# Mixture-of-experts output: weighted rows added into a token table by the scatter DMA

## What was changed

- The router's one-hot matmul now carries three columns for each slot in place of two: the token number plus one, and the slot's routing weight as a high and a low part. The weights land in `SLOTW`.
- The copy of Y out of PSUM on ScalarE multiplies each row by its weight (`scale=WC`); GpSimd puts the tile's column of weights in `WC`, one tile ahead.
- The scatter adds (`compute_op=ALU.add`) into `acc`, one row for each token, where it stored to `ys`, one row for each pair. An empty slot adds its row, weighted with zero, to one of 128 spare rows behind the 512, where it was out of bounds. So every scatter writes 128 rows.
- `acc` is filled with zeros by one DMA (640 rows) ahead of the loop.
- The tail reads 512 rows of `acc` straight into `AC2`; the weighing on ScalarE and the three multiply-adds for each group of tokens on VectorE are gone.

```diff
--- before.py
+++ after.py
...
@@ -95,7 +95,7 @@
           w_gate_up, b_gate_up, w_down, b_down, g_final, onehot, masks, out):
     band_dram = nc.dram_tensor("band_dram", (12, P, BAND), F32, kind="Internal").ap()
     h2_dram = nc.dram_tensor("h2_dram", (T, D), F32, kind="Internal").ap()
-    ys = nc.dram_tensor("ys", (T * TOPK, D), F32, kind="Internal").ap()
+    acc = nc.dram_tensor("acc", (T + P, D), F32, kind="Internal").ap()
 
     ctx = ExitStack()
     with ctx:
@@ -151,11 +151,13 @@
         SG = at("SG", 184, [P, 512])
         AC = at("AC", 186, [P, 2, 512])
         TOKF = at("TOKF", 190, [P, 2, 48])
+        SLOTW = at("SLOTW", 190.625, [P, 48])
+        SPARE = at("SPARE", 190.8125, [P, 1])
+        WC = at("WC", 190.84375, [P, 1])
         TOKC = at("TOKC", 190.5, [P, 2], I32)
         ROWC = at("ROWC", 190.53125, [P, 2], I32)
         SEL = at("SEL", 192, [64, P], F32R)
         TOKV = at("TOKV", 192.5, [P, NT * TOPK])
-        ROWV = at("ROWV", 192.5625, [P, NT * TOPK])
         TILEV = at("TILEV", 192.625, [P, 48])
         IOTA = at("IOTA", 193, [P, P])
         ID2 = at("ID2", 193.5, [64, E])
@@ -201,15 +203,17 @@
         IOTA48 = RT[0:1, 15, 64:112]
         TT = RT[0:1, 17:29, :].rearrange("p b n -> p (b n)").rearrange("p (i e) -> p i e", e=E)
 
-        GR = at("GR", 16, [P, NT, TOPK, D])
-
-        PAST = at("PAST", 0, [P, NT * TOPK, 48])
-        INT = at("INT", 3, [P, NT * TOPK, 48])
-        WHO = at("WHO", 6, [P, NT * TOPK, 2, 48], F32R)
+        ZERO = at("ZERO", 16, [P, D])
+
+        PAST = at("PAST", 96, [P, NT * TOPK, 48])
+        INT = at("INT", 99, [P, NT * TOPK, 48])
+        WTS = at("WTS", 102, [P, NT * TOPK, 48])
+        WHO = at("WHO", 0, [P, NT * TOPK, 3, 48], F32R)
         SLOTS = at("SLOTS", 112, [P, NT * TOPK, P], F32R)
         TA = at("TA", 12, [P, NT * TOPK])
         MA = at("MA", 12.0625, [P, NT * TOPK])
         EMPTY = at("EMPTY", 12.125, [P, 48])
+        EROW = at("EROW", 12.3125, [P, 48])
         AC2 = at("AC2", 96, [P, NT, D])
         GF = at("GF", 112, [P, D])
         FJ = at("FJ", 144, [P, NT, D])
@@ -398,9 +403,13 @@
                                  down_v[bass.ds(e, 1), h, q].rearrange("a p n -> (a p) n")).then_inc(ring_in[slot], 16)
 
             sp.dma_start(XB[:], x_v).then_inc(x_back, 16)
+            sp.wait_ge(zero_made, 1)
+            sp.dma_start(acc.rearrange("(t p) d -> p t d", p=P), ZERO[:].unsqueeze(1).broadcast_to([P, NT + 1, D])
+                         ).then_inc(acc_zeroed, 16)
             for t in range(NT):
                 if t == NT - 1:
                     sp.wait_ge(wout_done, NT)
+                    sp.wait_ge(acc_zeroed, 16)
                     for q in range(4):
                         load(0, 0, q - 4, ("gu", 0, q))
                     for q in range(2):
@@ -432,10 +441,9 @@
                 load(e, i, 6 + q, ("dn", 1, q))
             sp.wait_ge(pe_chunk, last_tile * CHUNKS + CHUNKS)
             sp.dma_start(GF[:], rep(g_final, D)).then_inc(misc_in, 16)
-            sp.wait_ge(y_stored, last_tile * 16 + 16)
+            sp.wait_ge(y_added, last_tile * 16 + 16)
             for t in range(NT):
-                sp.dma_start(GR[:, t], ys[t * P * TOPK:(t + 1) * P * TOPK, :].rearrange("(p j) d -> p j d", j=TOPK)
-                             ).then_inc(rows_in[t], 16)
+                sp.dma_start(AC2[:, t, :], acc[t * P:(t + 1) * P, :]).then_inc(rows_in[t], 16)
             for t in range(NT):
                 sp.wait_ge(final_ready, t + 1)
                 sp.dma_start(out_v[:, t, :], AC2[:, t, :]).then_inc(stored, 16)
@@ -660,7 +668,7 @@
 
             pe.wait_ge(slots_placed, 1)
             for n in range(NT * TOPK):
-                mm = pe.matmul(PS[:, 6, 0:96], SLOTS[:, n, :], WHO[:, n].rearrange("p a i -> p (a i)"),
+                mm = pe.matmul(PS[:, 6, 0:144], SLOTS[:, n, :], WHO[:, n].rearrange("p a i -> p (a i)"),
                                start=(n == 0), stop=(n == NT * TOPK - 1))
             mm.then_inc(slots_ready, 1)
 
@@ -892,7 +900,8 @@
             def keep_y(i, k):
                 act.wait_ge(pe_chunk, i * CHUNKS + (k + 5))
                 act.wait_ge(y_free, i + 1)
-                act.activation(Y[:], PSF[:, 6 * 512:8 * 512], ACT.Copy).then_inc(y_kept, 1)
+                act.wait_ge(weight_ready, i + 1)
+                act.activation(Y[:], PSF[:, 6 * 512:8 * 512], ACT.Copy, scale=WC[:, 0:1]).then_inc(y_kept, 1)
 
             for k in range(-4, -1):
                 hi(0, k)
@@ -932,14 +941,7 @@
             hi(i, 7)
             keep_y(i, 7)
 
-            def weigh(t):
-                act.wait_ge(rows_in[t], 16)
-                act.activation(AC2[:, t, :], GR[:, t, 0, :], ACT.Copy, scale=WJ[:, t, 0:1]).then_inc(first_ready, 1)
-
-            weigh(0)
             for t in range(NT):
-                if t + 1 < NT:
-                    weigh(t + 1)
                 act.wait_ge(sum_ready, t + 1)
                 act.activation(FJ[:, t, :], AC2[:, t, :], ACT.Square,
                                accum_out=ss[:, t:t + 1]).then_inc(squares, 1)
@@ -1209,7 +1211,12 @@
                 last = v.tensor_scalar(SLOTS[:, n, :], IOTA[:], MA[:, n:n + 1], None, ALU.is_equal)
             step(last)
             v.tensor_tensor(WHO[:, :, 0, :], INT[:], TOKV[:].unsqueeze(2).broadcast_to([P, NC, 48]), ALU.mult)
-            v.tensor_tensor(WHO[:, :, 1, :], INT[:], ROWV[:].unsqueeze(2).broadcast_to([P, NC, 48]), ALU.mult
+            for t in range(NT):
+                last = v.tensor_tensor(WTS[:, t * TOPK:(t + 1) * TOPK, :], INT[:, t * TOPK:(t + 1) * TOPK, :],
+                                       WJ[:, t, 0:TOPK].unsqueeze(2).broadcast_to([P, TOPK, 48]), ALU.mult)
+            step(last)
+            step(v.tensor_copy(WHO[:, :, 1, :], WTS[:]))
+            v.tensor_tensor(WHO[:, :, 2, :], WTS[:], WHO[:, :, 1, :].bitcast(F32), ALU.subtract
                             ).then_inc(slots_placed, 1)
 
             step(v.tensor_tensor(TT, IOTA48.unsqueeze(2).broadcast_to([1, 48, E]), tend[0:1].unsqueeze(1).broadcast_to([1, 48, E]), ALU.is_ge))
@@ -1218,9 +1225,13 @@
             v.tensor_scalar(LAST[0:1, 0:1], tend[0:1, E - 1:E], -1.0, None, ALU.add).then_inc(routed, 1)
 
             v.wait_ge(slots_ready, 1)
-            step(v.tensor_scalar(EMPTY[:], PS[:, 6, 48:96], 0.0, float(2 * T * TOPK), ALU.is_equal, ALU.mult))
-            v.tensor_tensor(TOKF[:, 0, :], PS[:, 6, 0:48], EMPTY[:], ALU.add)
-            v.scalar_tensor_tensor(out=TOKF[:, 1, :], in0=PS[:, 6, 48:96], scalar=-1.0, in1=EMPTY[:],
+            v.tensor_scalar(EMPTY[:], PS[:, 6, 0:48], 0.0, float(2 * T), ALU.is_equal, ALU.mult)
+            v.tensor_scalar(EROW[:], PS[:, 6, 0:48], 0.0, SPARE[:, 0:1], ALU.is_equal, ALU.mult)
+            step(v.tensor_copy(SLOTW[:], PS[:, 6, 48:96]))
+            v.tensor_tensor(SLOTW[:], SLOTW[:], PS[:, 6, 96:144], ALU.add)
+            v.scalar_tensor_tensor(out=TOKF[:, 0, :], in0=PS[:, 6, 0:48], scalar=-1.0, in1=EMPTY[:],
+                                   op0=ALU.add, op1=ALU.add)
+            v.scalar_tensor_tensor(out=TOKF[:, 1, :], in0=PS[:, 6, 0:48], scalar=-1.0, in1=EROW[:],
                                    op0=ALU.add, op1=ALU.add).then_inc(tables_ready, 1)
 
 
@@ -1300,10 +1311,6 @@
 
             for t in range(NT):
                 v.wait_ge(rows_in[t], 16)
-                v.wait_ge(first_ready, t + 1)
-                for j in range(1, TOPK):
-                    step(v.scalar_tensor_tensor(out=AC2[:, t, :], in0=GR[:, t, j, :], scalar=WJ[:, t, j:j + 1],
-                                                in1=AC2[:, t, :], op0=ALU.mult, op1=ALU.add))
                 v.tensor_tensor(AC2[:, t, :], AC2[:, t, :], ROW["gt2"][:], ALU.mult).then_inc(gated_sum, 1)
                 if t >= 1:
                     finish(t - 1)
@@ -1358,6 +1365,8 @@
                 second(u)
 
             g.wait_ge(set_free, len(UNITS))
+            g.wait_ge(mod_used, 4 + 16)
+            g.memset(ZERO[:], 0.0).then_inc(zero_made, 1)
             g.iota(IOTAE, pattern=[[1, E]], base=0, channel_multiplier=0, allow_small_or_imprecise_dtypes=True)
             g.iota(IOTA48, pattern=[[1, 48]], base=0, channel_multiplier=0, allow_small_or_imprecise_dtypes=True)
             g.iota(IOTA[:], pattern=[[1, P]], base=0, channel_multiplier=0, allow_small_or_imprecise_dtypes=True)
@@ -1365,9 +1374,9 @@
             for half in range(2):
                 step(g.affine_select(out=ID2[:], in_=ID2[:], compare_op=ALU.not_equal, fill=1.0, base=-32 * half,
                                      pattern=[[-1, E]], channel_multiplier=1))
-            g.iota(TOKV[:], pattern=[[P, NT], [0, TOPK]], base=0, channel_multiplier=1,
+            g.iota(TOKV[:], pattern=[[P, NT], [0, TOPK]], base=1, channel_multiplier=1,
                    allow_small_or_imprecise_dtypes=True)
-            g.iota(ROWV[:], pattern=[[P * TOPK, NT], [1, TOPK]], base=1, channel_multiplier=TOPK,
```

(14 more changed lines are left out.)

## The computation

```python
top_logit, top_e = lax.top_k(logits, TOP_K)                 # TOP_K = 4
weights = jax.nn.softmax(top_logit, axis=-1)
...
def expert_block(args):
    xb, e = args
    gu = xb @ w_gate_up[e] + b_gate_up[e]
    gate = jnp.minimum(gu[:, :D_FF], SWIGLU_LIMIT)
    up = jnp.clip(gu[:, D_FF:], -SWIGLU_LIMIT, SWIGLU_LIMIT)
    act = (up + 1.0) * gate * jax.nn.sigmoid(SWIGLU_ALPHA * gate)
    return act @ w_down[e] + b_down[e]
ys = lax.map(expert_block, (xs, block_e)).reshape(n_rows, D)
out = jnp.zeros((n_tok, D), h.dtype).at[row_tok].add(ys * row_w[:, None])
...
x = x + gt2 * moe_ffn(h, ...)
return rms_norm(x, g_final)
```

## The kernel as it stood

| what | value |
|---|---|
| measured time, median of 3 (lowest to highest) | 1913.29 us (1911.76 to 1914.24) |
| the profiled execution: span | 1909.9 us |
| PE busy | 1605.2 us, 84% |
| DVE busy | 1404.1 us, 74% |
| ACT busy | 990.4 us, 52% |
| POOL busy | 398.5 us, 21% |
| DMA queue q1 (weights and all plain transfers) | 474.70 MB, 68.3% of 16 engines |
| DMA queue q0 (gathers and scatters) | 9648 packets, 16.80 MB, 2.3% of 16 engines |
| scatter `ys<-Y` on POOL | 33 times, mean 2191 ns |
| read back `GR<-ys` | 4 DMAs of 2048 KB, 14.6 us from issue to landing (median) |

### Profiler output for the unedited kernel

One profiled execution on the slowest core, in us unless ns is written; L12 is line 12 of the kernel. 1 busy time (PEld: TensorE's weight loads), 2 busy tenths in 40 slices (PEclk: granted clock), 3 DMA queues, 4 the chain that ended last, 5 costly groups with the idle time before them and its releaser, 6 DMA issues.

```text
span 1909.9 us, 20481 instructions
## 1 busy us (share of the span) xinstructions
PE 1605.2 (84%) x6662; PEld 1185.6 (62%) x6662; DVE 1404.1 (74%) x1153; ACT 990.4 (52%) x846; POOL 398.5 (21%) x340
## 2 busy tenths in 40 slices
PE   2597886887489999999999999999999999999970
PEld 1454553435367777777777777777777777777760
DVE  3313466674588888888888888888888888888866
ACT  1032221410266666666666666666666666666642
POOL 1000000000122322222322322322222322223212
PEclk7699898898699999999999999999999999999995
DMA  8702323124389888889899899888889888899845
GB/s 216 287 6 72 102 90 130 50 83 165 119 288 327 323 314 325 310 319 327 322 327 338 307 329 344 305 326 325 302 322 333 306 326 327 307 326 334 303 170 220
DMA packets 201590, 494.21 MB, mean 259 GB/s; under 512 B 14510, under 2 KB 34138, under 8 KB 184096
## 3 DMA queue, kind: packets, MB, share of 16 engines
q1 hardware_dynamic: 190252, 474.70, 68.3%
q0 software_dynamic: 9648, 16.80, 2.3%
q10 hardware_dynamic: 1668, 2.43, 0.9%
HBM read 488.11 MB, written 23.86 MB: 268 GB/s over the span
## 4 chain that ended last, share of the span: by engine, by line
PE 56%; DVE 14%; POOL 10%; ACT 8%; issue 8%; DMA 3%; POOLq 1%; DVEq 0%; SPq 0%; ACTq 0%
PE PS L683 34%; ACT WH L877 7%; POOL AC L1406 5%; DVE WL L1234 5%; PE PS L485 4%; PE PS L639 3%; POOL UC L1403 2%; PE PS L491 2%; PE PS L691 2%; DMA MB<-in_w_mod 2%; PE PS L672 2%; POOL XG L1383 2%; PE PS L538 2%; PE PS L712 1%; DVE GC L1243 1%
## 5 line engine op out<-in xcount | busy, mean ns | idle before, releaser
L1234 DVE TENSOR_TENSOR WL<-RINGB,WH 128x2048 fp32r<-128x2048 f32 x396 | 966.9, 2461 | 231.9 <-ACT WH L877 231.9
L877 ACT ACTIVATE WH<-RINGB 128x2048 fp32r<-128x2048 f32 x396 | 751.3, 1913 | 280.4 <-PE PS L683 257.8
L683 PE MATMUL PS<-WH,XH 128*128 128x512 f32 x1056 | 422.2, 400 | 50.4 <-DVE WL L1234 48.0
L683 PE MATMUL PS<-WL,XH 128*128 128x512 f32 x1056 | 412.7, 391 | 0.0
L683 PE MATMUL PS<-WH,XL 128*128 128x512 f32 x1056 | 412.5, 391 | 0.0
L683 PEld LDWEIGHTS PS<-WH,XH 128*128 128x128 f32 x1056 | 199.7, 189 | 103.4 <-DVE WL L1234 61.9
L683 PEld LDWEIGHTS PS<-WL,XH 128*128 128x128 f32 x1056 | 198.8, 188 | 42.8
L683 PEld LDWEIGHTS PS<-WH,XL 128*128 128x128 f32 x1056 | 199.1, 189 | 38.3
L683 PE MATMUL PS<-WH,AH 128*128 128x512 f32 x528 | 213.1, 404 | 1.8 <-DVE AL L1248 1.5
L683 PE MATMUL PS<-WH,AL 128*128 128x512 f32 x528 | 206.2, 391 | 0.0
L683 PE MATMUL PS<-WL,AH 128*128 128x512 f32 x528 | 205.5, 389 | 0.0
(11 more groups left out here) (238 smaller groups left out, 1428.6 us busy)
## 6 DMA issues: line engine op xcount, KB each, us to landing
RINGB<-in_w_gate_up SPq DMA_DIRECT2D x264, 1024.0 KB, 5.4
RINGB<-in_w_down SPq DMA_DIRECT2D x132, 1024.0 KB, 6.2
MB<-in_w_mod SPq DMA_DIRECT2D x16, 1024.0 KB, 5.2
WIN<-in_w_in SPq DMA_DIRECT2D x3, 3072.0 KB, 26.3
MB<-in_w_mod SPq DMA_DIRECT2D x4, 2048.0 KB, 21.2
GR<-ys SPq DMA_DIRECT2D x4, 2048.0 KB, 14.6
WOUT<-in_w_out SPq DMA_DIRECT2D x1, 4096.0 KB, 12.5
band_dram<-BANDS ACTq DMA_DIRECT2D x1, 2304.0 KB
```

What stands on the lines that cost most here:

```text
L683: mm = pe.matmul(PS[:, banks + g, :], xs[:, j, :], ws[:, b, o:o + 512], start=(first and a == 0 and n == 0), stop=(last and a == 1 and n = ...
L877: act.activation(WH[:, b, :], RINGB[:, slot, :], ACT.Copy).then_inc(hi_done, 1)
L1234: v.tensor_tensor(WL[:, b, :], RINGB[:, slot, :], WH[:, b, :].bitcast(F32), ALU.subtract).then_inc(lo_done, 1)
```

## Measured

The edit cost 11.2% of the run time.

| | before | after |
|---|---|---|
| measured time, median | 1913.76 us | 2129.02 us |
| ratio, 95% interval | | 1.1119 (1.1091 to 1.1147) |
| profiled execution, span | 1909.9 us | 2130.0 us |
| granted TensorE clock, mean of the span | 0.942 | 0.898 |
| first copy of Y starts | 567.1 us | 575.6 us |

The kernel became 11% slower; all four executions of each kernel lie close together (1911.76 to 1918.65 us before, 2121.97 to 2134.30 us after). The starts of the first and last copy of Y (the line of Y in either trace) split the 220.1 us by which the span grew: 8.5 us ahead of the first (575.6 - 567.1), 228.7 us in the loop (1518.8 against 1290.1), and -17.1 us behind the last (35.6 against 52.7). The tail gave its saving; the loop took thirteen times as much.

A forecast was written before the change was run, and what follows sets the result against it. The prediction took the loop to decide, through GpSimd's wait for each scatter's landing: 1913 us, less 11 us net outside the loop, plus 48 us in it, gives 1950 us, range 1896 to 2050.

The forecast's parts named there:

- The tail: Behind the loop: the serial stretch of 44.2 us shrinks to 27 us, 17 us saved, against about 3 us for a slower last scatter.
- The routing costs 3 us: In the routing: DVE gets some three more operations of the 0.95 us kind, about 3 us more.
- A landing longer by 4 us: In the loop: each scatter lands 4 us later than the median 8.8 us, costing 1.5 us a tile, 48 us in all.
- The reason given: For the scatter's longer landing: it moves 128 rows in place of about 62 and must read each row before writing it.
- A slack of 2.5 us: In the loop: a scatter lands at 1392.7 us, the selector starts at 1395.24 us, so 2.5 us more landing costs nothing.
- Nothing between Y and the scatter: In the loop, ahead of the scatter: the forecast gave no added time there and took the issue at 1383.92 us.
- No cost in clock: In the loop: landing beyond the slack enters the tile's period nearly in full, 32 times; no term for a lower clock.
- its slow end: In the loop: a much slower adding DMA, 7 us more a scatter, would give about 2046 us; the range ends at 2050.
- The rival that the adds' traffic slows the weight loads: In the loop, from a follow-up's forecast: with the wait moved, period above 45 us, time above 2050 us; no chance given.

## Afterwards

### Why the prediction was wrong

The forecast was 1950 us, 1896 to 2050; the kernel took 2129.02 us, 215 us more than before. The main cause of the outcome: GpSimd does everything in one order, and in the loop it stands on the landing of each tile's scatter before it makes the next expert's selector, issues the gather and forms the gated product that TensorE needs. The change made the scatter issue 2.1 us later and land 3.7 us later still, more than the 1.4 us of slack there were, and TensorE waited 7.0 us a tile in place of 1.5 us. The waits come from two delays ahead of the same product: GpSimd's two small copies, held up by VectorE, and the slower landing of the add. In the 10 us behind these waits TensorE's granted clock was 0.81 in the median of the 32 tiles, and 1.00 before. With the wait for the landing moved behind the next gated product, and every row, add and copy kept, the kernel took 1906.27 us in place of 2129.02 us, and the kernel before took 1913.12 us beside it.

For a tile of the loop the prediction had 4 us of longer landing less 2.5 us of slack, 1.5 us. Measured were 2.1 us for the copies, 3.7 us of landing, less 1.4 us of slack, so a selector 4.4 us later; then 1.0 us more on GpSimd up to the end of the gated product (the gather's issue 1.9 us longer, the two products 0.9 us shorter), and 1.7 us of slower matmuls: together 7.1 us, the growth of the period from 40.7 to 47.8 us.

Point by point:

- **The tail: right in kind, 3 us short in size.** The prediction had 17 us less for the reads and the norm and 3 us more for the last scatter, 14 us saved. The stretch of reads and norm went from 44.2 to 23.9 us, 20 us less, and the last scatter landed in 6.3 us in place of 3.3 us. So from the start of the last copy of Y to the end of the span it was 52.7 us before and 35.6 us after, 17 us saved.
- **The routing costs 3 us: too small.** The loop's first copy of Y started 8.5 us later. The first gather issued 5.6 us later (501.46 against 495.84 us). VectorE's added work made about 1.3 us of it. The rest is GpSimd: ahead of this gather its copy of the weights and its copy of the gather's index took 2.33 and 2.26 us, each ending 0.04 us after one of VectorE's splits (its operation on each load of weights), where before the index copy alone began just ahead of a split and took 0.18 us. TensorE then started on the gathered rows 1.9 us later still, and 1 us came behind that; no run shows why. This price hangs on where the copies fall: in the changed kernel with a plain store the weight copy there took 0.18 us and the first copy of Y started at 571.4 us in place of 575.6 us.
- **A landing longer by 4 us: right.** The median went from 8.8 to 12.6 us. The reason given was half right. The add is the larger part: as a plain store of the same 128 rows the scatter landed in 10.0 us, 2.6 us less. The rows matter little: with only the real rows added it landed in 11.9 us, 0.7 us less. A third part comes from neither: in the kernel before with one more small copy ahead of the scatter, the plain store of real rows landed in 9.5 us in place of 8.8 us, as its issue on GpSimd took 3.0 us in place of 2.2 us. So 8.8 us and 0.7 (later place), 0.5 (rows, 9.5 to 10.0) and 2.6 (add) make the 12.6 us. The Trainium skill says in "DMA: Bandwidth & Descriptors", section "Rules for kernel authors", that an accumulating DMA reads its destination and writes it later. The trace agrees as far as time goes: with no weight loads beside it the scatter took 6.3 us against 3.3 us. It doesn't show the read itself, as the count of bytes read from HBM is 481.82 MB with the add and with the plain store. The same section adds that nothing holds the bytes in between; the kernel with the wait moved still waits for each scatter before it starts the next, and no run shows what comes of leaving that out.
- **A slack of 2.5 us: wrong, it was 1.4.** The prediction took the time from landing to the selector's start. But GpSimd first goes through register work (the loop's branch, the load of the next expert's number), which took 1.14 us in a tile of the trace after and 1.1 us in the median. So the time from a landing to the next busy instruction is not all slack.
- **Nothing between Y and the scatter: the step that failed first.** The new one-column copy of the weight was given no cost. It takes 0.48 us itself, which is the rest of the VectorE operation under way, and the index copy, until then 0.56 us for the same reason, has to sit out the next one: 2.25 us. In one tile after the change it ended at 1401.36 us, 0.04 us after the VectorE operation beside it (1401.32 us). This holds for the whole trace after: each of the 69 one-column copies that began while VectorE split weights ended 0.04 to 0.05 us after the end of a split and took 0.47 to 2.33 us, and the other 32 took 0.18 us. In the kernel before with only such a copy added, the index copy also took 2.25 us and ended 0.04 us after VectorE's (1393.83 and 1393.79 us), and that kernel took 2063.15 us in place of 1913.12 us. The Trainium skill, "GPSIMD Engine Reference", section "Specifications", says that GpSimd's SBUF interface is shared with VectorE and that VectorE's instructions with two SBUF inputs contend for it. The trace agrees: the splits read two SBUF tiles, and beside a VectorE operation with one SBUF input and one in PSUM (1415.62 to 1416.83 us) a one-column copy took 0.18 us. With the index copy alone made before Y is there, the changed kernel took 2049.34 us, 80 us less.
- **No cost in clock: wrong.** The prediction charged each us of waiting once. TensorE's busy time rose by 54.9 us for the same matmuls, because the granted clock in the 10 us after the wait was 0.81 in the median, where it was 1.00: part of that time was spent at the lower of the two levels, 1.2 and 2.4 GHz. The Trainium skill, "TensorE: Matmul & The Clock Gate", section "HAM oscillation — how this bites in real kernels", describes a loop that pays for idle gaps with a colder clock in every iteration; the trace agrees. That cost came nearly whole already with the shorter waits: in the kernel before with one copy added, TensorE waited 4.5 us a tile and its busy time grew by 55.3 us.

The sum, redone with what was measured: 8.5 us ahead of the loop, 175.7 us of waiting and 54.9 us of slower matmuls, less 17.1 us in the tail, is 222 us; the span grew by 220.1 us. The range was too narrow because its slow end allowed only for a slower DMA, where over a third of what delayed the landing (2.1 of 5.8 us) came from the two small copies and a quarter of the loss from the clock. The rival that the adds' traffic slows the weight loads fell with the wait for the landing moved: the same traffic, and a period of 40.80 us against 40.71 us before.

What is not shown: what inside the DMA makes the add's 2.6 us. GpSimd's issue was 0.6 us longer with the add than with the plain store (3.62 against 3.05 us, medians); the other 2.0 us lie behind it. Nor was the kernel before run with its own wait moved, so what the change is worth in the better order is known only as 1906 us against the old order's 1913 us.

### What to carry to other kernels

Before a DMA in a loop is made heavier, find which engine waits for its landing and what stands behind that wait in the same engine's order; here moving the wait a few instructions down was worth 223 us, and the change alone cost 215 us. The kernel before stood on the same edge: one more copy of one column ahead of its scatter cost it 150 us. Count the slack to the next thing that the critical engine needs, with the sequencer's own work and each small copy in it, and charge a TensorE wait that is exposed in every iteration more than once, for it also lowers the clock behind it (54.9 us on top of 175.7 us here).

A change can hold a real saving (17 us in the tail) and lose it through one ordering: judge the two apart.

### What the runs showed of the hardware

- A GpSimd copy of one column took 0.18 us when no VectorE operation with two SBUF inputs was under way as it began. When one was, it ended 0.04 to 0.05 us after the end of such an operation, in all 69 cases of the trace after and all 32 of the trace before, and took 0.5 to 2.3 us. One such copy added to the kernel before cost 150 us in 1913.
- An indirect scatter of 128 rows of 4 KB with add landed in 12.6 us (median) in the loop, beside the weight loads, and in 6.3 us without them; the same rows as a plain store in 10.0 and 3.3 us. Adding only the real rows (16.81 MB on the queue in place of 25.70 MB) saved 0.7 us of the landing.
- In one tile, behind a wait of 4.4 us, TensorE's granted clock was 0.73 over the next 10.7 us; behind waits of 1.5 us it was 1.00.
